# The heads of three stages: W_out split before the first tile, memory keys turned earlier, norm factors loaded by GpSimd

## The diff under test

gla_mix: the ring of raw W_out pieces has three buffers and not two; ScalarE and VectorE split W_out before the first tile's preparation and without waiting for the constants; GpSimd issues the first two tiles' loads of U before it builds the constants; TensorE waits for the split where the first projection begins. memory_kv: each half of the memory rows has its own load and semaphore, the weights go on ScalarE's queue with a semaphore each, the norm vector gc on GpSimd's. attend_route: both norm factors go on GpSimd's queue, ScalarE waits for them after its first square, copies the keys after two of the four rounded pieces, and TensorE waits for that copy in step 1.

```diff
 gla_mix
-        w_raw = ph.sb("w_raw", [P, 2, D])
+        w_raw = ph.sb("w_raw", [P, 3, D])
 gla_mix, gpsimd (load_u, load_x moved up unchanged)
+            load_u(at(pool, 0))
+            load_u(at(pool, 1))
             make_identity(pool, ident)
...
-            load_u(at(pool, 0))
-            load_u(at(pool, 1))
 gla_mix, scalar
-            load_weights(0)
-            load_weights(1)
-            act.wait_ge(consts, 1)
+            for k in range(3):
+                load_weights(k)
...
+            for k in range(KD):
+                if k == AW // P:
+                    act.wait_ge(goc_in, 16)
+                act.wait_ge(w_loaded[k % 3], 16 * (k // 3 + 1))
...
+                if 1 <= k < KD - 2:
+                    act.wait_ge(w_split, k)
+                    load_weights(k + 2)
             exps(at(act, 0))
             take_qkT(at(act, 0))
             weigh(at(act, 0))
-            act.wait_ge(goc_in, 16)
-            for k in range(KD):
-                act.wait_ge(w_loaded[k % 2], 16 * (k // 2 + 1))
...
-                if 1 <= k < KD - 1:
-                    act.wait_ge(w_split, k)
-                    load_weights(k + 1)
 gla_mix, vector
-            dve.wait_ge(consts, 1)
+            for k in range(KD):
+                dve.wait_ge(w_rounded, k + 1)
...
+            dve.wait_ge(consts, 1)
             scale_qk(at(dve, 0))
             group_weights(at(dve, 0))
             mix_groups(at(dve, 0))
-            dve.wait_ge(goc_in, 16)
-            for k in range(KD):
...
 gla_mix, tensor
             def project(m, j, ks):
                 if ks[0] == 0:
+                    if number(m) == 0:
+                        pe.wait_ge(w_split, KD)
...
             turn_qk(at(pe, 0))
-            pe.wait_ge(w_split, KD)
             tiles(pe, step)
 memory_kv, sync
-            sp.dma_start(x[:, :, :], mem[0].rearrange("(m p) d -> p m d", p=P)).then_inc(loaded, 16)
-            sp.dma_start(gc[:, :], mem_g[0].rearrange("(k p) -> p k", p=P), allow_slow_non_contiguous=True
-                         ).then_inc(loaded, 16)
-            sp.dma_start(kg[:, :, :], ...).then_inc(loaded, 16)
-            for i, src in enumerate((w_k, w_v)):
-                sp.dma_start(w[i][:, :, :], src[0].rearrange("(k p) n -> p k n", p=P)).then_inc(w_loaded, 16)
+            for m in range(NM):
+                sp.dma_start(x[:, m, :], mem[0].rearrange("(m p) d -> m p d", p=P)[m]).then_inc(x_loaded[m], 16)
+            sp.dma_start(kg[:, :, :], ...).then_inc(kg_in, 16)
 memory_kv, gpsimd
+            pool.dma_start(gc[:, :], mem_g[0].rearrange("(k p) -> p k", p=P), allow_slow_non_contiguous=True
+                           ).then_inc(gc_in, 16)
             make_identity(pool, ident)
 memory_kv, scalar
-            act.wait_ge(consts, 1)
-            act.wait_ge(loaded, 48)
+            for i, src in enumerate((w_k, w_v)):
+                act.dma_start(w[i][:, :, :], src[0].rearrange("(k p) n -> p k n", p=P)).then_inc(w_loaded[i], 16)
             for m in range(NM):
+                act.wait_ge(x_loaded[m], 16)
 memory_kv, vector: waits for gc_in and kg_in where they are read
 memory_kv, tensor
-            pe.wait_ge(w_loaded, 32)
             for m in range(NM):
                 pe.wait_ge(xT_ready, m + 1)
                 for i in range(2):
+                    pe.wait_ge(w_loaded[i], 16)
 attend_route, sync to gpsimd
-            sp.dma_start(g2c[:, :], ...).then_inc(g_in, 16)
-            sp.dma_start(qgc[:, :], ...).then_inc(g_in, 16)
+            pool.dma_start(g2c[:, :], ...).then_inc(g_in, 16)
+            pool.dma_start(qgc[:, :], ...).then_inc(g_in, 16)
             make_identity(pool, ident)
 attend_route, scalar
+            square_h(at(act, 0))
             act.wait_ge(g_in, 32)
-            square_h(at(act, 0))
             for c in range(MH):
                 round_weights(c)
...
-            act.wait_ge(mk_turned, 1)
-            for j in range(2):
-                ins = act.activation(kT[...], s_ps[j][...], ACT.Copy, scale=qgc[:, 0:1])
-            ins.then_inc(mk_ready, 1)
+                if c == 1:
+                    act.wait_ge(mk_turned, 1)
+                    for j in range(2):
+                        ins = act.activation(kT[...], s_ps[j][...], ACT.Copy, scale=qgc[:, 0:1])
+                    ins.then_inc(mk_ready, 1)
 attend_route, tensor
-            pe.wait_ge(mk_ready, 1)
             def step(s, b, c, d, e):
...
                 if c:
+                    if number(s) == 1:
+                        pe.wait_ge(mk_ready, 1)
```

More of the change, by code:

```diff
@@ L923, in gla_mix @@
         goc_in, consts, state_in, oas_in = (ph.load(n) for n in ("goc_in", "consts", "state_in", "oas_in"))
-        w_loaded, w_rounded, w_split = ph.loads("w_loaded"), ph.load("w_rounded"), ph.load("w_split")
+        w_loaded, w_rounded, w_split = ph.loads("w_loaded", 3), ph.load("w_rounded"), ph.load("w_split")
         zf_loaded, zb_loaded = ph.loads("zf_loaded"), ph.loads("zb_loaded")
@@ L995, in _, with load_u, load_x @@
         def _(pool):
+            xr = x_prompt[0].rearrange("(t r) d -> t r d", r=P)
+            Ur = [m.rearrange("(t r) w -> t r w", r=P) for m in U]
+            def load_u(t):
+                pool.wait_ge(mixed, t.back2)
+                for g in range(3):
+                    pool.dma_start(u[:, t.p, g, :], Ur[g][t.t]).then_inc(u_loaded[t.p], 16)
+            def load_x(t):
+                pool.wait_ge(h_stored[t.p], t.dma)
+                pool.dma_start(h[:, t.p, :], xr[t.t]).then_inc(x_loaded[t.p], 16)
+            load_u(at(pool, 0))
+            load_u(at(pool, 1))
             make_identity(pool, ident)
@@ L1059, in load_weights @@
             def load_weights(k):
-                act.dma_start(w_raw[:, k % 2, :], w_out[0][k * P:(k + 1) * P]).then_inc(w_loaded[k % 2], 16)
-            load_weights(0)
-            load_weights(1)
-            act.wait_ge(consts, 1)
+                act.dma_start(w_raw[:, k % 3, :], w_out[0][k * P:(k + 1) * P]).then_inc(w_loaded[k % 3], 16)
+            for k in range(3):
+                load_weights(k)
             def exps(t):
@@ L1134, in step @@
                     take_qkT(t.next)
+            for k in range(KD):
+                if k == AW // P:
+                    act.wait_ge(goc_in, 16)
+                act.wait_ge(w_loaded[k % 3], 16 * (k // 3 + 1))
+                if k < AW // P:
+                    act.activation(w_hi[:, k, :], w_raw[:, k % 3, :], ACT.Copy).then_inc(w_rounded, 1)
+                else:
+                    act.activation(w_hi[:, k, :], w_raw[:, k % 3, :], ACT.Copy, scale=goc[:, 0:1]
+                                   ).then_inc(w_rounded, 1)
+                if 1 <= k < KD - 2:
+                    act.wait_ge(w_split, k)
+                    load_weights(k + 2)
             exps(at(act, 0))
@@ L1298, in sample @@
                 outputs(t, SAMPLE)
+            for k in range(KD):
+                dve.wait_ge(w_rounded, k + 1)
+                if k < AW // P:
+                    dve.tensor_tensor(w_lo[:, k, :], w_raw[:, k % 3, :], w_hi[:, k, :], ALU.subtract
+                                      ).then_inc(w_split, 1)
+                else:
+                    dve.scalar_tensor_tensor(w_lo[:, k, :], w_raw[:, k % 3, :], goc[:, 0:1], w_hi[:, k, :],
+                                             ALU.mult, ALU.subtract).then_inc(w_split, 1)
+            dve.wait_ge(consts, 1)
             scale_qk(at(dve, 0))
@@ L1779, in memory_kv @@
         y_ps = [[ph.ps(f"yps{i}{m}") for i in range(2)] for m in range(NM)]
-        loaded, w_loaded, consts, stored = (ph.load(n) for n in ("loaded", "w_loaded", "consts", "stored"))
+        gc_in, kg_in, consts, stored = (ph.load(n) for n in ("gc_in", "kg_in", "consts", "stored"))
+        x_loaded, w_loaded = ph.loads("x_loaded"), ph.loads("w_loaded")
         x_summed, scaled, turned, xT_ready, projected, squared, summed, k_done, v_done = (
@@ L1787, in _ @@
         def _(sp):
-            sp.dma_start(x[:, :, :], mem[0].rearrange("(m p) d -> p m d", p=P)).then_inc(loaded, 16)
-            sp.dma_start(gc[:, :], mem_g[0].rearrange("(k p) -> p k", p=P), allow_slow_non_contiguous=True
-                         ).then_inc(loaded, 16)
-            sp.dma_start(kg[:, :, :], k_g[0].unsqueeze(0).unsqueeze(0).to_broadcast([P, MH, MD])).then_inc(loaded, 16)
-            for i, src in enumerate((w_k, w_v)):
-                sp.dma_start(w[i][:, :, :], src[0].rearrange("(k p) n -> p k n", p=P)).then_inc(w_loaded, 16)
+            for m in range(NM):
+                sp.dma_start(x[:, m, :], mem[0].rearrange("(m p) d -> m p d", p=P)[m]).then_inc(x_loaded[m], 16)
+            sp.dma_start(kg[:, :, :], k_g[0].unsqueeze(0).unsqueeze(0).to_broadcast([P, MH, MD])).then_inc(kg_in, 16)
             for m in range(NM):
@@ L1827, in _ @@
                 dve.tensor_scalar(xs[:, m, :], x[:, m, :], ss[:, m, 1:2], None, ALU.mult).then_inc(scaled, 1)
+            dve.wait_ge(gc_in, 16)
             for m in range(NM):
@@ L1831, in _ @@
```

(18 more changed lines are left out.)

## The program it belongs to

```python
# gla_mix: mixer B's output, then the output projection
o_b = rmsnorm(o_b, p['gla_out_g']).reshape(*lead, B_V_WIDTH) * jax.nn.silu(br)
o = jnp.concatenate([o_a.reshape(*lead, A_WIDTH), o_b], axis=-1)
h = x + o @ p['w_out']                                   # (.., 1024) @ (1024, 1024)
# memory_kv: keys and values of 256 memory rows
mn = rmsnorm(mem, p['mem_norm'])
mk = rmsnorm((mn @ p['mem_w_k']).reshape(bsz, N_MEM, MEM_HEADS, MEM_HEAD_DIM), p['mem_k_g'])
mv = (mn @ p['mem_w_v']).reshape(bsz, N_MEM, MEM_HEADS, MEM_HEAD_DIM)
# attend_route: attention to that memory
hn = rmsnorm(h, p['norm2'])
q = rmsnorm((hn @ p['mem_w_q']).reshape(*lead, MEM_HEADS, MEM_HEAD_DIM), p['mem_q_g'])
s = jnp.einsum('blhd,bmhd->bhlm', q, mk) * (MEM_HEAD_DIM ** -0.5)
```

## The kernel as it stood

| what | value |
|---|---|
| median of 3 runs | 9771.94 us |
| the profiled execution's own time | 9766.06 us |
| its span in the trace | 9764.5 us |
| TensorE busy | 9096.3 us (93%) |
| VectorE, ScalarE, GpSimd busy | 6981.1, 5257.4, 714.8 us |
| granted TensorE clock, mean | 0.964 of full |
| head of gla_mix | 2529 to about 2577 us |
| memory_kv | 3178 to about 3241 us |
| head of attend_route | 3241 to about 3273 us |

### Its profile

How to read it: one execution, slowest core, us unless ns; L and a number is a source line. 1 busy time by engine, 2 the same in 40 slices (tenths; PEclk the granted TensorE clock), 3 DMA queues, 4 the chain that set the end, 5 groups by cost and what they waited for, 6 DMA issues and landing times.

```text
span 9764.5 us, 145524 instructions
## 1 busy us (share of the span) xinstructions
PE 9096.3 (93%) x43664; PEld 7051.4 (72%) x43665; DVE 6981.1 (71%) x11348; ACT 5257.4 (54%) x7987; POOL 714.8 (7%) x667
## 2 busy tenths in 40 slices
PE   8989979987799699679999999999999999999995
PEld 6768868873487578557777777777777777777774
DVE  4444445553487466478888888888888888888885
ACT  2223336661222344227666676666766667666674
POOL 1100000000110000000000000000000000000001
PEclk9999989998899899789999999999999999999998
DMA  8421133334343322112333233332343343333233
GB/s 291 147 85 73 71 109 124 123 125 165 111 165 129 129 97 99 53 73 88 125 124 129 86 127 105 127 107 86 128 134 116 93 139 126 106 106 128 86 128 89
DMA packets 282743, 1135.77 MB, mean 116 GB/s; under 512 B 43891, under 2 KB 53222, under 8 KB 242726
## 3 DMA queue, kind: packets, MB, share of 16 engines
q1 hardware_dynamic: 161238, 734.21, 20.4%
q0 software_dynamic: 68720, 245.96, 10.2%
q10 hardware_dynamic: 52704, 154.62, 4.5%
HBM read 2748.02 MB, written 297.71 MB: 312 GB/s over the span
## 4 chain that ended last, share of the span: by engine, by line
PE 55%; DMA 1%; issue 0%; ACT 0%; POOLq 0%; DVE 0%; POOL 0%; ACTq 0%; DVEq 0%
PE ex_hps L3021 25%; PE ex_yps L3021 17%; PE ex_hps L3033 11%; PE ex_tps L3009 3%; DMA out<-ex_y,ex_to 1%; DMA ex_xg<-x_rows,ex_idx 0%; ACT ex_to L2859 0%; DMA ex_gt<-slot_gates 0%; POOLq L2659 0%; DVE ex_y L2969 0%; ACT ex_xT_hi L2870 0%; POOLq L2814 0%; POOL ex_tbl L2784 0%; POOLq L2801 0%; ACTq L2859 0%
## 5 line engine op out<-in xcount | busy, mean ns | idle before, releaser
L2929 DVE TENSOR_TENSOR ex_w_lo<-ex_w,ex_w_hi 128x1024 fp32r<-128x1024 f32 x1800 | 2078.0, 1217 | 50.9 <-ACT ex_w_hi L2846 40.4
L2846 ACT ACTIVATE ex_w_hi<-ex_w 128x1024 fp32r<-128x1024 f32 x1800 | 1842.1, 1055 | 292.4 <-PE ex_hps L3021 260.7
L2936 DVE TENSOR_TENSOR ex_w_lo<-ex_w,ex_w_hi 128x1024 fp32r<-128x1024 f32 x1192 | 1431.2, 1221 | 88.7 <-ACT ex_w_hi L2854 14.8
L2854 ACT ACTIVATE ex_w_hi<-ex_w 128x1024 fp32r<-128x1024 f32 x1192 | 1266.7, 1063 | 333.4 <-PE ex_hps L3021 226.5
L3021 PE MATMUL ex_hps<-ex_w_hi,ex_xT_hi 128*128 128x512 f32 x3600 | 1123.2, 393 | 0.0
L3021 PE MATMUL ex_hps<-ex_w_lo,ex_xT_hi 128*128 128x512 f32 x3600 | 1111.9, 390 | 0.0
L3021 PE MATMUL ex_hps<-ex_w_hi,ex_xT_lo 128*128 128x512 f32 x3600 | 1108.9, 389 | 0.0
L3033 PE MATMUL ex_hps<-ex_w,ex_xT 128*128 128x512 f32 x2400 | 1056.6, 593 | 2.1 <-ACT ex_xT_hi L2870 1.6
L3033 PEld LDWEIGHTS ex_hps<-ex_w,ex_xT 128*128 128x128 f32 x2400 | 455.7, 190 | 518.3 <-issue 505.0
L3021 PEld LDWEIGHTS ex_hps<-ex_w_hi,ex_xT_lo 128*128 128x128 f32 x3600 | 675.9, 188 | 144.1
L3021 PEld LDWEIGHTS ex_hps<-ex_w_lo,ex_xT_hi 128*128 128x128 f32 x3600 | 675.8, 188 | 142.4
(11 more groups left out here) (460 smaller groups left out, 14013.3 us busy)
## 6 DMA issues: line engine op xcount, KB each, us to landing
ex_w<-in_exp_w SPq DMA_DIRECT2D x648, 2048.0 KB
ex_w<-in_exp_w SPq DMA_DIRECT2D x644, 1024.0 KB
ex_b<-in_exp_b SPq DMA_DIRECT2D x162, 1024.0 KB
ex_b<-in_exp_b SPq DMA_DIRECT2D x161, 512.0 KB
dl_qkv<-z_rows SPq DMA_DIRECT2D x96, 512.0 KB
mx_h<-h_rows SPq DMA_DIRECT2D x66, 512.0 KB, 4.3
p_x<-in_x_prompt SPq DMA_DIRECT2D x64, 512.0 KB
out<-in_cache_swa_k SPq DMA_DIRECT2D x8, 4080.0 KB
```

The source lines that it names most:

```text
L2846: act.activation(w_hi[:, u % RING, :], unit1(u), ACT.Copy).then_inc(u1_hi, 1)
L2854: act.activation(w_hi[:, (U1 + k) % RING, :], w2_sb[:, k, :], ACT.Copy).then_inc(u2_hi, 1)
L2929: dve.tensor_tensor(w_lo[:, u % RING, :], unit1(u), w_hi[:, u % RING, :], ALU.subtract).then_inc(u1_lo, 1)
L2936: dve.tensor_tensor(w_lo[:, (U1 + k) % RING, :], w2_sb[:, k, :], w_hi[:, (U1 + k) % RING, :], ALU.subtract).then_inc(u2_lo, 1)
```

## Measured

New time over old: 0.9973, so close to no change.

The changed kernel took 9742.94 us (median of 12 runs, 9732.82 to 9757.99), against 9770.3 us before (median of 12 runs, 9766.31 to 9775.63). The ratio is 0.9973, with a 95% interval of 0.9966 to 0.9981, so between 19 and 33 us are saved, and 27.4 us by the medians. The profiled execution took 9750.3 us; it lies in the upper part of the runs, and its span is 15.7 us shorter than that of the profiled execution before.

The account below looks back on a forecast made before the run. TensorE was taken as busy 93% of the span, with a barrier ending each stage, so a head's loss is lost whole. Savings of 21 + 7 + 5 = 33 us in three heads gave 9739 us, range 9729 to 9750.

Parts of the forecast that it names:

- gla_mix's 21 us: gla_mix's head: W_out's split goes first, ending near 2553; first tile's mask comes near 2561, not 2582.16, saving 21 us.
- attend_route's 5 us: attend_route's head: turn of h beside the splitting saves 2 to 2.5 us, an earlier first square perhaps 2.5 more.
- Memory_kv's 7 us: memory_kv: square needs half the rows, first products W_k alone; products start near 3195.5, not 3202.81, saving about 7 us.
- The strongest rival: Late norm factors in both later stages and crowded gla_mix transfers: about 9800 us; slower by over 0.2% had chance 0.02.
- Each head's saving should reach the end: All three heads: stages end in barriers and tiles are untouched, so each saving reaches the end, 33 us in all.

## Review

### Why the forecast of the time held, and which of its terms did not

The forecast was 9739 us with 9729 to 9750, from 21 + 7 + 5 = 33 us saved in three heads. Measured were 9742.94 us, 27.4 us less than the 9770.3 us before. The range held, but two of the three terms were too large: the heads saved 14.1 + 7.1 + 1.4 = 22.6 us in the traces.

**The main cause of the gain** is that W_out's split no longer stands between the first tile's preparation and its work. In gla_mix the first projection comes 55.8 us after the stage's first transfer is issued, where it came 69.9 us after it: 14.1 us of the 22.6 us that the heads save. With gla_mix's change alone the kernel took 9750.76 us, 17.1 us under the kernel before in the same session (9767.85 us). Whether the third buffer for raw pieces or the new order brings this was not tried apart. The reordering of memory_kv's loads adds 7.1 us (56.0 us for the stage, 63.1 before), and attend_route's head 1.4 us.

**The step that failed first was gla_mix's 21 us.** It held that the wait for the constants goes, and that the split, ending near 2553, 23.9 us after the stage's first issue in the kernel before, sets the first tile, so that the mask over the first tile's attention comes 31.9 us after that issue. The split ended 2.7 us later, 26.6 us after the first issue; that 2553.84 reads like the forecast is chance, for the stage began 1.9 us earlier in the changed kernel's trace. And the constants became the later of the two: TensorE waited 31.82 us for them, until 2555.95, and the mask came at 39.0 us. GpSimd had issued the loads of U (attention data of the first two tiles) first, and its next drain, the instruction between a step and one that reads its result, then stood for 11.06 us; in the kernel before, with no load ahead of it, the same drain took 0.19 us. With the loads of U put back behind the constants the pause was 0.19 us, the mask came at 34.0 us, 19.0 us earlier than in the kernel before, the first projection at 49.7 us, and the time was 9734.47 us. With U still first but seven fills moved ahead of the drain, the fills ran during the transfers, the pause shrank to 7.18 us and the projection came at 50.2 us. So of the 21 us at the mask, 19.0 were there without the pause; the estimate of the split was 2 to 3 us too early, and what was missed was a wait inside GpSimd that a mere change of order makes. Moving U forward bought nothing: in the kernel with U behind the constants the first tile never waited for U.

A smaller part is contention. From the identity's select to the last constant GpSimd needed 12.5 us, where it needed 10.0 us before, and three selects account for the difference. One over a single column ran from 2549.87 to 2551.05 and took 1.18 us, where it took 0.19 us before; it ended just behind a VectorE split (2551.00). One over 64 x 64 elements took 1.09 us and not 0.28, beside a split that took 1.98 us where others took 1.28 us. With U's loads behind the constants the same steps still needed 12.1 us, so this part does not explain the pause. The Trainium skill, "SBUF — State Buffer", section "SBUF: two separate sides", says that VectorE and GpSimd share a pair of ports as an exclusive lock, taken also by VectorE operations with two SBUF inputs against GpSimd operations that read SBUF. The trace agrees: the split reads two SBUF tiles, the select reads one, and where they meet the select's row is longer, or both rows are.

**The second miss was attend_route's 5 us**, of which 2.5 were to come from an earlier first square once it no longer waits for the query norm. It came 10.8 us after the stage's first issue, and 10.35 us before. The norm had been the last of the waits, but by the semaphore events in the trace the rows of h landed only 0.5 us ahead of it (3250.79 and 3251.31), so no more than 0.5 us was to be had there. In the changed kernel these rows took longer, 7.5 us from issue to landing and not 6.3. Taking the last waiter away left the next one. The other half, the turn of h beside the splitting, was nearly right: from the first square to the first product of q it took 19.9 us and not 21.7, 1.8 us less where 2 to 2.5 were forecast. The copy and the turn no longer stand behind the last piece, but the copy still takes ScalarE 1.27 us between the pieces. With the first square 0.4 us later, 1.4 us are left.

**Memory_kv's 7 us was right in size, but not in what limits it.** The products were to start early on half of the rows and W_k alone, limited by the chain of norm and turns. They start 17.0 us after the first issue, not 24.8, without W_v; but the row of their start names W_k as the last wait. By then, at 3185.97, the first half of the rows had been turned since 3183.55 and the second since 3185.71, so it is W_k's landing that sets the start, and waiting for both halves would have cost nothing.

**The strongest rival did not come.** It had the norm factors land some 25 us late on GpSimd's queue. In the changed kernel they landed 8.1 us after their issue in memory_kv, and in attend_route 6.5 us after the first of the two was issued, ahead of the rows of h.

**"Each head's saving should reach the end" held only in part.** In all four kernels with the new head, the rest of gla_mix was 2.7 to 6.9 us longer than before; in the kernel with the other two changes alone it was within 0.1 us. In the changed kernel's profile the loss lies in the last tile: a window of 20 us has a granted clock of 0.75, and the one that answers to it before has 0.99, at a TensorE that is busy throughout in both. Ahead of that stretch TensorE had waited 1.83 us for VectorE in both, and from there the changed kernel's 512-column products ran with records of 0.63 us and not 0.39 us; before, the same low stretch ended some two groups of products earlier. A later group of 16 products took 5.33 us and not 3.64. Over the 40 us from that wait the mean granted clock, and how much longer the rest of gla_mix was, go together in all six traces: 0.93 in the two kernels with the old head (0 and 0.1 us); 0.87 with U's loads put back behind the constants and with gla_mix's change alone (2.7 and 3.1 us); 0.79 in the changed kernel and with seven fills moved ahead of the drain (6.9 and 5.7 us). Why the new head shifts the clock was not tried and stays open. This also limits what the timings can say: with the other two stages' changes alone the median moved by 1.9 us, while the trace shows 9 us of shorter pieces.

**That the forecast came so near is in part luck.** In the two profiled executions the heads' 22.6 us less the 6.9 us given back make 15.7 us, as much as the spans differ (the pieces that no edit touched add and take about 2 us each), below the interval of 19 to 33 us. Those two are one of the longer runs of the changed kernel (9750.3 us, just outside the forecast's range) and one of the kernel before that is shorter than all of its twelve (9766.06 us). The twelve runs of the changed kernel reach from 9732.82 us, at a mean granted clock of 0.967, to 9757.99 us, at 0.964. The medians' 27.4 us is more than the heads saved, and no trace places the difference.

### What to carry to other kernels

Before a transfer is put ahead of other work on GpSimd, look for a drain behind it: here the drain held the constants up until the transfers had landed, and with U behind the constants, or the fills ahead of the drain, the head was 6.1 or 5.6 us shorter, 5.0 or 4.0 of them at the mask. When a wait for several things is shortened by its last one, price the next one too: in attend_route the rows of h had landed only 0.5 us ahead of the norm, and half of the forecast was gone. Where several stages change, cut the traces at the stages' first issues; the heads and memory_kv repeat within some tenths of a us between traces of kernels with the same edit there, where twelve runs of the changed kernel spread over 25 us.

### What the runs showed that was not expected

GpSimd's drain behind its own transfers pauses in every stage where the change put a load first: 11.06 us behind 1.62 MB of U, and 7.15 and 5.05 us behind norm factors of some 4 KB, against 0.19 or 0.20 us without. The length does not follow the bytes; it follows when the transfers land. By the semaphore events the last load of U landed at 2542.86, and GpSimd's next row starts at 2543.30. With seven fills moved ahead of the drain it was 2548.21 and 2548.65, and with gla_mix's change alone 2547.58 and 2548.02: 0.44 us each time, behind pauses of 11.06, 7.18 and 12.47 us. For the small loads the next row starts 0.24 to 0.27 us behind the landing (3177.51 and 3177.75, 3231.87 and 3232.14 in the changed kernel). In the two later stages the pause cost little or nothing: in memory_kv the first turn waited for the identity until 3178.15, when its rows were ready at 3177.88, and W_k set the start of the products anyway. U's loads landed 8.3 to 11.4 us after their issue, where the view gives it. This is the DMA view of the changed kernel from 2526 to 2560, 40 slices of 0.85 us:

```profile
GB/s 0 0 0 73 222 371 424 401 412 422 391 386 379 399 409 413 389 378 396 407 378 412 414 376 386 159 130 366 121 0 0 0 0 0 0 0 10 0 0 0
...
q10 hardware_dynamic: 1296, 4.20, 34.8%
q1 hardware_dynamic: 864, 1.84, 14.3%
q0 software_dynamic: 480, 1.62, 12.3%
...
gm_u<-u_rows POOLq DMA_DIRECT2D x6, 264.0 KB, 10.1
```

For 17 us the transfers run at about 400 GB/s, shared by W_out on ScalarE's queue (q10), Z on SyncE's (q1) and U on GpSimd's (q0). Issuing U earlier gave the split nothing and cost it nothing: it ended 26.6 us after the first issue with U first and with U behind the constants. The Trainium skill, "DMA: Bandwidth & Descriptors", section "Queues, rings and completion order", says that each DMA engine goes round the queues that have work for it; the trace agrees as far as it goes: from 2531 to 2543 us the three queues' packets took 43%, 26% and 35% of the engines' time. In every kernel here a select stands right behind the drain, so that the drain waits, and not the select, was not tried apart; the fills alone are seen to run during the transfers.
